# Turning keys and queries by transposing DMAs from SP instead of TensorE transposes and ScalarE copies, in a streaming retention encoder layer

## The chip, the cores and the metric

One Trainium2 chip (trn2), all 8 cores. Each core works on one prompt stream of 4,096 frames and one running stream of 16 frames, with the same weights and no traffic between cores. The metric is the device time of one execution in microseconds (us), that of the slowest core; lower is better.

## The reference

One layer in two halves, on `x` of 4096 x 1024 per core:

```
h   = RMSNorm(x);  p = h @ w_in -> q | k | v | g | B | C | hc      (7 groups, 512 columns each)
q, k = rotary(q), rotary(k) / sqrt(128)                            (4 heads of 128)
scores = q k^T * decay;  o = scores v + q S * decay                (S: state carried along the chunks)
ret = RMSNorm_head(o) * silu(g);  cnv = B * dwconv3(C * hc)
x   = x + RMSNorm(concat[ret, cnv] @ w_out)
h2  = RMSNorm(x);  f = (gelu(dwconv3(h2 @ w_up)) * (h2 @ w_gate)) @ w_down
x   = x + RMSNorm(f)
```

The scores contract over the 128 components of a head, so TensorE needs keys and queries with these components on the partitions. The rotary step leaves them with frames on the partitions, so each block of 128 frames has to be turned, 4 heads of 128 x 128 bf16 for the keys and 4 for the queries. The state update uses the keys as they are (`kte`, with the decay to the end of the chunk folded in), and the same decayed keys are the ones that are turned.

## The kernel before, in words

Stage 1 (projections, retention, short convolution, output projection) goes over `NT = 8` tiles of 512 frames, stage 2 (the feed-forward half) over the same 8 tiles again. This case is about stage 1, which takes the first 617 us.

**Slots.** A tile of stage 1 has 36 slots, each a group of 8 matmuls of 512 columns into one PSUM bank. Their order is written out in `order_of(t)`. From the second tile on: slots 0 to 7 are k0 v0 k1 v1 k2 v2 k3 v3 (the digit is the row block of 128 frames); then q0 hc0 q1 c0 q2 hc1 q3 c1 b0 hc2 c2 g0 b1 hc3 c3 g1 b2 g2 g3 b3 (slots 8 to 27), then the 8 slots of the output projection. `bank_of(t, n)` gives each slot its bank: from slot 10 on, slot n takes the bank of slot n-4, and TensorE first waits until that bank has been read (`freed`): a q or k bank by VectorE's `rotate` (line 743 and the two after it), v and hc banks by ScalarE, b and c banks by VectorE.

**Steps between slots.** Every engine walks through the same slots n = 0 to 35 in order and does what small tables give it at that n (each is `by_tile(first tile, later tiles)`). Nothing ties an engine to a slot but its semaphore waits, and each engine, the issuing queue of SP too, does its own list strictly in order. For the later tiles, ahead of slot n:

- TensorE: `KTR` (4, 7, 9, 10) turns kte of block 0 to 3, `QTR` (13, 15, 20, 21) turns q of block 0 to 3, `RTR` turns the retention output. All go through `head_turn` (line 428): 4 transposes into the one PSUM tile `pK`, after waiting that ScalarE has emptied it (`s_trc`). `SCO` (15, 20, 23, 27) are the scores of a block (line 552), `KVO` (17, 21, 24, 28) the state product (line 517) and the output of a block; it waits for `Pm`, the masked scores.
- ScalarE: `head_copy` (line 1097) copies `pK` to kT or qT at the same steps; `pre_square` (line 1061) at `NSQ` (1, 3, 9, 11) squares the four row blocks of the next tile, each from its `xa` buffer, and waits for the DMA that loads it.
- VectorE: `rms_a` (line 687) at `NRM` (3, 4, 9, 12) waits for those squares; `pre_scale` (line 695) at `NSC` (5, 7, 11, 15) writes the normed row block `hb`; in slots of k and q it does `rotate` and `turn_rows` (lines 743 to 752); `Pm` (line 815) at `PMS` (15, 20, 23, 26).
- GpSimd: kte (line 1354) one slot after each k slot, from the rotated keys; the power for the norm (line 1307); the casting DMAs of the feed-forward weights.
- SP issues DMAs: `load_x` (line 1447) at `XLD` (0, 1, 9, 11) loads the four `xa` blocks of the next tile, `turn_h` (line 1508) at `NTR` (9, 11, 16, 19) turns `hb` into the next `hT` by a transposing DMA of 128 x 1024, and from n = 18 on the closing of the first tile's rows, and the stores of the output projection at `FST` (30, 32, 34, 35).

At one step n, VectorE's `rms_a` at 9 stands after slot 9 and ahead of the rotation of q1 (slot 10); there are two `xa` buffers, so the load at n = 9 waits that `pre_scale` has read the block before.

Of the kernel before, what the change touches and what calls it, by code (L numbers as in the profile page):

```python
# [21 lines left out]
NT = 8  # L22
# [16 lines left out]
KTR = by_tile((4, 5, 6, 7), (4, 7, 9, 10))  # L39
# [115 lines left out]
    return 16 * ((u - parity) // 2 + 1)  # L155


def head_turns(t):
    return [(kind, s) for n in range(36) for kind, steps in (("k", KTR), ("q", QTR), ("r", RTR)) for s in range(4) if steps[t][s] == n]


TRK = [{e: i for i, e in enumerate(head_turns(t))} for t in range(NT)]


def build_program():
# [182 lines left out]
    with contextlib.ExitStack() as es:  # L348
# [70 lines left out]
        def _(e):  # L419
# [6 lines left out]
                x.then_inc(s_pT, 1)  # L426

            def head_turn(i, t, src):
                v = 12 * t + TRK[t]["kqr"[i // 4], i % 4]
                if v >= 1:  # L430
                    e.wait_ge(s_trc, v)
                for h in range(H):
                    x = e.transpose(out=pK[:, h * 128:(h + 1) * 128], in_=src[:, h * 128:(h + 1) * 128], identity=ident)
                x.then_inc(s_trk, 1)
# [63 lines left out]
            def extras(t, n):  # L498
                sample(t, n)
                if t == 0 and n == 6:  # L500
                    e.wait_ge(s_pTc, 4)
                    e.wait_ge(d_cst, 16 * 5)
                    e.transpose(out=PXf[:, 108:184], in_=T2[0:76, :], identity=ident_f[0:76, 0:76])
                    e.transpose(out=PXf[:, 0:108], in_=T1[0:108, :], identity=ident_f[0:108, 0:108]).then_inc(s_pT, 1)
                if n in KTR[t]:
                    s = KTR[t].index(n)
                    e.wait_ge(s_kte, 4 * t + s + 1)
                    head_turn(s, t, kte[:, s])
                if n in QTR[t]:
                    s = QTR[t].index(n)  # L510
                    e.wait_ge(s_qr, 8 * t + 4 + s + 1)
                    head_turn(4 + s, t, qrot[:, s])
                if n in KVO[t]:
                    s = KVO[t].index(n)
                    e.wait_ge(s_pm, 4 * t + s + 1)
                    for h in range(H):
                        x = e.matmul(R0[:, h * 128:(h + 1) * 128], lhsT=kte[:, s, h * 128:(h + 1) * 128], rhs=v_sb[:, s, h * 128:(h + 1) * 128], start=True, stop=True)
                    x.then_inc(s_kv, 1)
                    if 4 * t + s > 1:
                        e.wait_ge(s_retb, 4 * t + s - 1)  # L520
                    if t == 0 and s == 1:
                        e.wait_ge(s_pTc, 5)
                    if s == 0 and t == ST:
                        e.wait_ge(s_sdv, SD["gs"])
                    elif s == 0 and t == ST + 1:
                        e.wait_ge(s_sact, SA["rt"])
                    elif s == 0 and t == ST + 2:
                        e.wait_ge(s_ev, FIN_S + 1)
                    elif s == 0:
                        e.wait_ge(*freed(t, 9))  # L530
                    if 4 * t + s > 0:
                        e.wait_ge(s_S, 4 * t + s)
                    cu = (4 * t + s) % 2
                    for h in range(H):
                        e.matmul(OB[s % 2][:, h * 128:(h + 1) * 128], lhsT=Pm[:, h, :], rhs=v_sb[:, s, h * 128:(h + 1) * 128], start=True, stop=False)
                        x = e.matmul(OB[s % 2][:, h * 128:(h + 1) * 128], lhsT=qT[:, h, s * 128:(s + 1) * 128], rhs=S_bf[:, cu, h, :], start=False, stop=True)
                    x.then_inc(s_o, 1)
                if n in SCO[t]:
                    s = SCO[t].index(n)
                    e.wait_ge(s_trc, 12 * t + TRK[t]["q", s] + 1)  # L540
                    if s > 0:
                        e.wait_ge(s_Sh, 4 * t + s)
                    elif t == ST:
                        e.wait_ge(s_sact, SA["tr"])
                    elif t == ST + 1:
                        e.wait_ge(s_sdv, SD["mix"])
                    elif t == ST + 2:
                        e.wait_ge(s_ev, FIN_S + 1)
                    else:
                        e.wait_ge(*freed(t, 8))  # L550
                    for h in range(H):
                        x = e.matmul(R0[:, h * 128:(h + 1) * 128], lhsT=kT[:, h, s * 128:(s + 1) * 128], rhs=qT[:, h, s * 128:(s + 1) * 128], start=True, stop=True)
                    x.then_inc(s_sc, 1)
                if n in RTR[t]:
                    s = RTR[t].index(n)
                    e.wait_ge(s_retb, 4 * t + s + 1)
                    head_turn(8 + s, t, ret_b[:, s % 2])
# [5 lines left out]
            for t in range(NT):  # L563
                tb = t % 2
                for n, (kind, i) in enumerate(ORDER[t]):
# [20 lines left out]
                            x = e.matmul(out, lhsT=slab[:, SLAB[kind], k, i * 128:(i + 1) * 128], rhs=hT[:, tb, k, 0:512], start=(k == 0), stop=(k == 7))  # L586
                    else:
                        half = int(kind[1])
                        e.wait_ge(s_trc, 12 * t + TRK[t]["r", i] + 1)
                        if i == 0:  # L590
                            e.wait_ge(s_mix, 4 * t + 4)
                        if t == 0 and i == 0:
# [91 lines left out]
        def _(e):  # L684
# [117 lines left out]
            def extras(t, n):  # L802
# [27 lines left out]
                if n in RET[t]:  # L830
# [2 lines left out]
                    e.wait_ge(s_gs, w + 1)  # L833
                    e.wait_ge(s_rpw, w + 1)
                    if w >= 2:
                        e.wait_ge(s_trk, 12 * ((w - 2) // 4) + TRK[(w - 2) // 4]["r", (w - 2) % 4] + 1)
                    for h in range(H):
                        x = e.scalar_tensor_tensor(out=ret_b[:, s % 2, h * 128:(h + 1) * 128], in0=OB[s % 2][:, h * 128:(h + 1) * 128], scalar=st_r[:, w % 2, 8 + h:9 + h],
                                                   in1=gs[:, s, h * 128:(h + 1) * 128], op0=ALU.mult, op1=ALU.mult)
# [59 lines left out]
            for t in range(NT):  # L899
                for n, (kind, i) in enumerate(ORDER[t]):  # L900
# [3 lines left out]
                    if kind in ("k", "q"):  # L904
# [6 lines left out]
                        rotate(bank, 128, rot[:, 4 * t + i], rot_t[:, r % 2, 0], rot_t[:, r % 2, 1], s_rot)  # L911
                        if kind == "q":
                            e.wait_ge(s_kte, 4 * t + i + 1)
                        elif t > 0:
                            e.wait_ge(s_trk, 12 * (t - 1) + TRK[t - 1]["q", i] + 1)
                        e.wait_ge(s_rot, r + 1)
                        turn_rows(rot_t[:, r % 2, 0], rot_t[:, r % 2, 1], qrot[:, i]).then_inc(s_qr, 1)
                    elif kind == "g":
# [126 lines left out]
        def _(e):  # L1045
# [46 lines left out]
                    fin_square(y_unit(tt, s), DEC if s == 4 else 128)  # L1092

            def head_copy(i, t, dst):
                v = 12 * t + TRK[t]["kqr"[i // 4], i % 4]
                e.wait_ge(s_trk, v + 1)
                e.activation(out=dst, in_=pK.rearrange("p (h c) -> p h c", h=H), func=AF.Copy).then_inc(s_trc, 1)

# [29 lines left out]
            def extras(t, n):  # L1128
                closing(closing1, t, n, 0)
                sample(t, n)  # L1130
                if n in KTR[t]:
                    s = KTR[t].index(n)
                    head_copy(s, t, kT[:, :, s * 128:(s + 1) * 128])
                if n in QTR[t]:
                    s = QTR[t].index(n)
                    head_copy(4 + s, t, qT[:, :, s * 128:(s + 1) * 128])
                if n in RSQ[t]:
                    s = RSQ[t].index(n)
                    w = 4 * t + s
# [81 lines left out]
            def gelu(q):  # L1221
                if q >= 2:
                    e.wait_ge(s_am, q - 1)
                if q == 0:
                    e.wait_ge(s_trk, 12 * NT - 4)
                e.wait_ge(s_a2, q + 1)
                e.activation(out=gl[:, q % 2, :], in_=acc2[:, q % 2, :], func=AF.Gelu_apprx_tanh).then_inc(s_ge, 1)  # L1227

# [207 lines left out]
        def _(e):  # L1436
# [110 lines left out]
            for t in range(NT):  # L1547
                for n in range(36):
# [132 lines left out]
```

## Time and profile before

| | us |
|---|---|
| median of 3 runs | 1969.08 (1968.04 to 1970.44) |
| the profiled execution | 1966.46 |
| its span on the slowest core (core 3), first to last instruction | 1964.9 |
| spans of the 8 cores | 1954.2 to 1964.9 |
| TensorE busy, of that span | 1921.5 (98%) |
| VectorE, ScalarE, GpSimd busy | 1096.0, 827.8, 442.7 |

The profiled execution is 2.6 us below the median, and 1.6 us of it lie outside the span. "Busy" counts an engine's instructions from start to end with overlaps counted once; the matmul rows of a timeline therefore print a length (1.89 us for 8 matmuls) that is longer than the distance to the next row (1.73 us), because the last matmul of a group still runs when the next group starts. "Idle before" is in square brackets, with the instruction that ended it. A DMA's landing is counted from the start of its issue.

### The profile page before, as it was taken

What the parts mean: (1) busy time and instruction counts of PE and PEld (TensorE: products, weight loads), DVE (VectorE), ACT (ScalarE), POOL (GpSimd) and SP (SyncE); (2) the same over time, 40 slices, a digit from 0 to 9 for tenths busy, and PEclk for the clock granted to TensorE, in tenths of its full rate; (3) what the DMA queues carried; (4) which work ended last, traced back from release to release, by engine and by line L of the source; (5) the groups of instructions that cost most, each with busy time, mean ns of one, the idle gap of its engine ahead of it and who ended that gap; (6) DMA issues with size and microseconds to landing.
All of it is one profiled execution on the core that took longest, in us unless ns stands there. A gap on an engine that the chain in (4) does not pass through costs nothing.

```text
span 1964.9 us, 34377 instructions; the slowest of 8 cores (1954.2 to 1964.9 us)
## 1 busy us (share of the span) xinstructions
PE 1921.5 (98%) x10334; PEld 947.2 (48%) x10334; DVE 1096.0 (56%) x2069; ACT 827.8 (42%) x1699; POOL 442.7 (23%) x877
## 2 busy tenths in 40 slices
PE   6899999999999999999999999999999999999998
PEld 3444444544444444444787544444444444444444
DVE  7664655755744761772575177247527716733542
ACT  4553544544544541551463055135316504622431
POOL 3343433533432210220121022012102201200100
PEclk9999999999999999999999999999999999999999
DMA  9777676776788961783474167347427715733521
GB/s 175 164 154 134 93 165 136 132 172 138 137 159 283 305 210 54 234 239 101 151 238 149 67 212 236 105 146 250 147 102 242 225 65 188 231 128 108 152 84 66
DMA packets 148455, 318.30 MB, mean 162 GB/s; under 512 B 72664, under 2 KB 74528, under 8 KB 148272
## 3 DMA queue, kind: packets, MB, share of 16 engines
q1 hardware_dynamic: 138896, 282.54, 47.3%
q0 software_dynamic: 9376, 33.56, 12.2%
q8 instruction: 86, 1.41, 0.3%
q14 instruction: 97, 0.79, 0.2%
HBM read 281.64 MB, written 77.34 MB: 183 GB/s over the span
## 4 chain that ended last, share of the span: by engine, by line
PE 92%; DMA 4%; DVE 1%; ACT 1%; issue 1%; POOL 0%; DVEq 0%; SPq 0%; ACTq 0%; POOLq 0%
PE GA L638 14%; PE RR L638 14%; PE GB L638 12%; PE GB L660 11%; PE RR L660 6%; PE GA L660 6%; PE GA L581 4%; PE GB L581 4%; PE GA L586 4%; PE GB L586 4%; DMA f_d<-po 2%; PE GB L599 2%; PE GA L599 2%; PE GA L635 1%; PE PX L635 1%; PE RR L635 1%
## 5 line engine op out<-in xcount | busy, mean ns | idle before, releaser
L1007 DVE SCALAR_TENSOR_TENSOR yc<-tmp,cvec,yc 128x512 f32<-128x512 f32 x256 | 192.3, 751 | 250.6 <-ACT yc L1257 249.8
L638 PE MATMUL GA<-hT,slab 128*128 128x512 bf16 x1232 | 280.3, 381 | 0.0
L638 PE MATMUL RR<-hT,slab 128*128 128x512 bf16 x1232 | 278.5, 379 | 0.0
L638 PE MATMUL GB<-hT,slab 128*128 128x512 bf16 x1120 | 253.2, 379 | 0.0
L1412 POOL COPY tmp<-halo_f 128x2 f32<-128x2 f32 x256 | 123.5, 483 | 471.4 <-DVE yc L1011 471.4
L638 PEld LDWEIGHTS GA<-hT,slab 128*128 128x128 bf16 x1232 | 121.0, 98 | 146.7 <-issue 2.5
L1011 DVE SCALAR_TENSOR_TENSOR yc<-tmp,cvec,yc 128x512 f32<-128x512 f32 x256 | 190.3, 743 | 0.8
L638 PEld LDWEIGHTS RR<-hT,slab 128*128 128x128 bf16 x1232 | 120.5, 98 | 145.4
L954 DVE TENSOR_SCALAR st_y<-st_y 128x1 f32<-128x1 f32 (+1 forms) x32 | 4.9, 154 | 331.2 <-ACT junk L1237 331.2
L638 PEld LDWEIGHTS GB<-hT,slab 128*128 128x128 bf16 x1120 | 109.7, 98 | 132.1
L1227 ACT ACTIVATE qrot<-yc 128x512 bf16<-128x512 f32 x256 | 161.5, 631 | 15.9 <-DVE yc L1011 15.9
L1250 ACT ACTIVATE tmp<-GA 128x512 f32<-128x512 f32 x93 | 55.5, 597 | 156.1 <-PE GA L638 126.6
L1416 POOL TENSOR_TENSOR st_y<-st_y,small 128x1 f32<-128x1 f32 (+1 forms) x33 | 18.1, 548 | 456.1 <-DVE st_y L954 443.3
L581 PE MATMUL GA<-slab,hT 128*128 128x512 bf16 x456 | 109.8, 387 | 1.1 <-DMA slab<-w_in 1.1
L1250 ACT ACTIVATE tmp<-RR 128x512 f32<-128x512 f32 x93 | 55.5, 597 | 129.7 <-PE RR L638 110.3
L581 PE MATMUL GB<-slab,hT 128*128 128x512 bf16 x440 | 103.6, 381 | 0.0
L586 PE MATMUL GB<-hT,slab 128*128 128x512 bf16 x376 | 90.5, 384 | 0.0
L1237 ACT ACTIVATE junk<-GB 128x1024 bf16<-128x1024 f32 x14 | 14.3, 1023 | 169.8 <-PE GB L660 169.8
L586 PE MATMUL GA<-hT,slab 128*128 128x512 bf16 x360 | 85.0, 379 | 0.0
L1250 ACT ACTIVATE tmp<-GB 128x512 f32<-128x512 f32 x70 | 41.8, 597 | 95.3 <-PE GB L638 95.3
L1354 POOL TENSOR_TENSOR kte<-qrot,te_t 128x512 bf16<-128x512 bf16 x32 | 47.4, 1482 | 143.1 <-DVE qrot L752 125.2
L581 PEld LDWEIGHTS GA<-slab,hT 128*128 128x128 bf16 x456 | 43.9, 99 | 51.2 <-issue 5.3
(384 smaller groups left out, 3216.8 us busy)
## 6 DMA issues: line engine op xcount, KB each, us to landing
slab<-wug_d SPq DMA_DIRECT2D x256, 512.0 KB, 4.6
f_d<-po SPq DMA_DIRECT2D x32, 512.0 KB, 4.3
wug_d<-w_ug POOLq DMA_DIRECT2D x32, 512.0 KB, 7.0
xr<-xp SPq DMA_DIRECT2D x32, 512.0 KB, 6.9
x_d<-xr SPq DMA_DIRECT2D x32, 512.0 KB, 6.5
xr<-x_d SPq DMA_DIRECT2D x32, 512.0 KB, 4.2
yp<-xr SPq DMA_DIRECT2D x31, 512.0 KB, 2.6
xa<-xp SPq DMA_DIRECT2D x30, 512.0 KB, 5.6
```

The source lines that it names most:

```text
L581: x = e.matmul(out, lhsT=hT[:, tb, k, i * 128:(i + 1) * 128], rhs=slab[:, SLAB[kind], k, :], start=(k == 0), stop=(k == 7))
L586: x = e.matmul(out, lhsT=slab[:, SLAB[kind], k, i * 128:(i + 1) * 128], rhs=hT[:, tb, k, 0:512], start=(k == 0), stop=(k == 7))
L599: x = e.matmul(out, lhsT=lhs, rhs=slab[:, 7 + half, k, :], start=(k == 0), stop=(k == 7))
L635: x = e.matmul(out[:, 2 * lo:2 * lo + w], lhsT=wugv[:, q % NWUG, u, k, :], rhs=hT[:, t % 2, k, lo:lo + w], start=(k == 0), stop=(k == 7))
L638: x = e.matmul(pair[:, u * 512:(u + 1) * 512], lhsT=wugv[:, q % NWUG, u, k, :], rhs=hT[:, t % 2, k, 0:512], start=(k == 0), stop=(k == 7))
L660: x = e.matmul(pair[:, half * 512:(half + 1) * 512], lhsT=actv(c)[:, s * 128:(s + 1) * 128], rhs=wdv(half, c), start=(c == 0), stop=(c == 31))
L1007: e.scalar_tensor_tensor(out=a, in0=up[:, 1:513], scalar=fwc(c, 1), in1=a, op0=ALU.mult, op1=ALU.add).then_inc(s_a1, 1)
L1011: e.scalar_tensor_tensor(out=a, in0=up[:, 0:512], scalar=fwc(c, 0), in1=a, op0=ALU.mult, op1=ALU.add).then_inc(s_a2, 1)
L1227: e.activation(out=gl[:, q % 2, :], in_=acc2[:, q % 2, :], func=AF.Gelu_apprx_tanh).then_inc(s_ge, 1)
L1250: e.activation(out=by_half(t, up_sb[:, q % 2, 2:514]), in_=up_ap(t, c), func=AF.Copy).then_inc(s_cu, 1)
L1354: e.tensor_tensor(out=heads(kte[:, i]), in0=heads(qrot[:, i]), in1=te_t[:, 1, :].unsqueeze(2).broadcast_to([128, H, 128]), op=ALU.mult).th ...
L1412: e.tensor_copy(out=up_sb[:, q % 2, 0:2], in_=halo_f[:, c, :]).then_inc(s_hi, 1)
```

## The change

From the second tile on, the four key turns and the query turns of blocks 1 to 3 are no longer done by `head_turn` and `head_copy`, but by `dma_start_transpose` from SP, straight from kte and qrot to kT and qT. Query block 0 and the retention output are turned as before. `KDM` and `QDM` give the steps at which SP issues them; at a step they stand ahead of `load_x` and `turn_h`. TensorE waits for the DMA's semaphore ahead of the scores, VectorE ahead of writing the query buffer again.

```diff
+KDM = (3, 5, 7, 9)
+QDM = (None, 13, 15, 17)
+
+def by_dma(t, kind, s):
+    return t > 0 and (kind == "k" or (kind == "q" and s > 0))
...
 # TensorE, extras
-                if n in KTR[t]:
+                if t == 0 and n in KTR[t]:
                     s = KTR[t].index(n)
                     e.wait_ge(s_kte, 4 * t + s + 1)
                     head_turn(s, t, kte[:, s])
                 if n in QTR[t]:
                     s = QTR[t].index(n)
-                    e.wait_ge(s_qr, 8 * t + 4 + s + 1)
-                    head_turn(4 + s, t, qrot[:, s])
+                    if not by_dma(t, "q", s):
+                        e.wait_ge(s_qr, 8 * t + 4 + s + 1)
+                        head_turn(4 + s, t, qrot[:, s])
...
                 if n in SCO[t]:
                     s = SCO[t].index(n)
-                    e.wait_ge(s_trc, 12 * t + TRK[t]["q", s] + 1)
+                    if by_dma(t, "k", s):
+                        e.wait_ge(d_kT[s], 16 * t)
+                    if by_dma(t, "q", s):
+                        e.wait_ge(d_qT[s], 16 * t)
+                    else:
+                        e.wait_ge(s_trc, TRK[t, "q", s] + 1)
...
 # ScalarE, extras
-                if n in KTR[t]:
+                if t == 0 and n in KTR[t]:
                     s = KTR[t].index(n)
                     head_copy(s, t, kT[:, :, s * 128:(s + 1) * 128])
...
 # SP, ahead of load_x and turn_h of the same n
+                    for i in [i for i in range(4) if t > 0 and KDM[i] == n]:
+                        e.wait_ge(s_kte, 4 * t + i + 1)
+                        e.wait_ge(s_sc, 4 * (t - 1) + i + 1)
+                        e.dma_start_transpose(out=kT[:, :, i * 128:(i + 1) * 128], in_=kte[:, i]).then_inc(d_kT[i], 16)
+                    for i in [i for i in range(4) if t > 0 and QDM[i] == n]:
+                        e.wait_ge(s_qr, 8 * t + 4 + i + 1)
+                        e.wait_ge(s_slot, 36 * t)
+                        e.dma_start_transpose(out=qT[:, :, i * 128:(i + 1) * 128], in_=qrot[:, i]).then_inc(d_qT[i], 16)
                     if n in XLD[t] and t + 1 < NT:
                         load_x(pre_unit(t + 1, XLD[t].index(n)))
```

The count `TRK` of turns that go through `pK` is renumbered to the turns that are left.

## Rows read from the trace of the kernel before

**Rows 1.** Windows, tile 5 of stage 1 (us, busy by engine, TensorE clock, DMA share, GB/s).

```profile
401.85:475.78 73.93, 70.70 (x401) 34.76 (x400) 44.53 (x109) 35.19 (x84) 28.16 (x32) 0.98 0.72 149
```

**Rows 2.** Timeline, TensorE, tile 5: start us, us, instruction, idle before and releaser.

```profile
416.34 0.38 PE L433 MATMUL PX<-ident,kte 128*128 128x128 bf16 x4 [2.02 <-ACT kT L1097]
416.56 2.66 PE L581 MATMUL GB<-slab,hT 128*128 128x512 bf16 x8
419.01 2.85 PE L581 MATMUL RR<-slab,hT 128*128 128x512 bf16 x8
...
431.01 1.89 PE L581 MATMUL GA<-slab,hT 128*128 128x512 bf16 x8
...
436.63 0.39 PE L517 MATMUL RR<-v_sb,kte 128*128 128x128 bf16 x4
...
444.66 0.39 PE L433 MATMUL PX<-ident,qrot 128*128 128x128 bf16 x4
444.88 0.39 PE L517 MATMUL RR<-v_sb,kte 128*128 128x128 bf16 x4
```

**Rows 3.** Timeline, VectorE, tile 5: masked scores of row block 1.

```profile
444.05 0.68 DVE L815 TENSOR_TENSOR Pm<-RR,mask 128x512 bf16<-128x512 f32 x1
```

**Rows 4.** Timeline, GpSimd: kte of row block 3, tiles 1 to 6.

```profile
117.51 1.95 POOL L1354 TENSOR_TENSOR kte<-qrot,te_t 128x512 bf16<-128x512 bf16 x1 [0.61 <-DVE qrot L752]
...
194.01 3.20 POOL L1354 TENSOR_TENSOR kte<-qrot,te_t 128x512 bf16<-128x512 bf16 x1 [2.86 <-DVE qrot L752]
...
272.11 1.95 POOL L1354 TENSOR_TENSOR kte<-qrot,te_t 128x512 bf16<-128x512 bf16 x1 [2.36 <-DVE qrot L752]
...
346.54 1.95 POOL L1354 TENSOR_TENSOR kte<-qrot,te_t 128x512 bf16<-128x512 bf16 x1 [0.93 <-DVE qrot L752]
...
419.69 1.95 POOL L1354 TENSOR_TENSOR kte<-qrot,te_t 128x512 bf16<-128x512 bf16 x1 [0.59 <-DVE qrot L752]
...
491.90 1.95 POOL L1354 TENSOR_TENSOR kte<-qrot,te_t 128x512 bf16<-128x512 bf16 x1 [0.59 <-DVE qrot L752]
```

**Rows 5.** By tile xa, 417.5 to 421 us: the loads at steps 9 and 11.

```profile
L1447 SPq DMA_DIRECT2D xa<-xp x2: 328/330/333, 417.8 to 420.8; - x2
...
DMA to landing us min/median/max: 3.8/3.9/4.0
```

**Rows 6.** Timeline, ScalarE, tile 5: square at step 9.

```profile
424.41 1.05 ACT L1061 ACTIVATE junk<-xa 128x1024 bf16<-128x1024 f32 x1
```

**Rows 7.** Timeline, VectorE, tile 5, steps 9 to 15.

```profile
425.65 0.15 DVE L687 TENSOR_SCALAR st_a<-st_a 128x1 f32<-128x1 f32 x1 [1.72 <-ACT junk L1061]
...
431.40 0.15 DVE L687 TENSOR_SCALAR st_a<-st_a 128x1 f32<-128x1 f32 x1
433.00 0.69 DVE L743 TENSOR_TENSOR tmp<-GA,wx 128x512 bf16<-128x512 f32 x1 [1.46 <-PE GA L581]
...
435.07 0.68 DVE L815 TENSOR_TENSOR Pm<-RR,mask 128x512 bf16<-128x512 f32 x1
```

**Rows 8.** Timeline, SP's queue, tile 5: the transposing DMA at step 9.

```profile
418.24 1.22 SPq L1508 DMA_TRANSPOSE hT<-hb  x1
```

**Rows 9.** DMA issues: transposing DMAs of hb, count, median us to landing.

```profile
hT<-hb SPq DMA_TRANSPOSE x28, 4.6
```

**Rows 10.** Timeline, TensorE: state product of row block 0, tiles 1, 2, 3, 4, 6.

```profile
132.77 0.39 PE L517 MATMUL RR<-v_sb,kte 128*128 128x128 bf16 x4
...
212.57 0.39 PE L517 MATMUL RR<-v_sb,kte 128*128 128x128 bf16 x4
...
289.12 0.39 PE L517 MATMUL RR<-v_sb,kte 128*128 128x128 bf16 x4
...
362.78 0.39 PE L517 MATMUL RR<-v_sb,kte 128*128 128x128 bf16 x4
...
507.16 0.39 PE L517 MATMUL RR<-v_sb,kte 128*128 128x128 bf16 x4
```

**Rows 11.** Timeline, TensorE, tile 2: an idle time ahead of step 1.

```profile
175.37 1.89 PE L448 MATMUL RR<-slab,hT_s 128*16 128x512 bf16 x8 [1.10 <-ACT po L1072]
```

More of the change, by code:

```diff
@@ L155, in store_count @@
     return 16 * ((u - parity) // 2 + 1)
+KDM = (3, 5, 7, 9)
+QDM = (None, 13, 15, 17)
+def by_dma(t, kind, s):
+    return t > 0 and (kind == "k" or (kind == "q" and s > 0))
 def head_turns(t):
-    return [(kind, s) for n in range(36) for kind, steps in (("k", KTR), ("q", QTR), ("r", RTR)) for s in range(4) if steps[t][s] == n]
-TRK = [{e: i for i, e in enumerate(head_turns(t))} for t in range(NT)]
+    return [(t, kind, s) for n in range(36) for kind, steps in (("k", KTR), ("q", QTR), ("r", RTR)) for s in range(4) if steps[t][s] == n and not by_dma(t, kind, s)]
+TRK = {e: i for i, e in enumerate(e for t in range(NT) for e in head_turns(t))}
 def build_program():
@@ L383, in build_program @@
         d_out = sem("d_out")
+        d_kT = [sem("d_kT%d" % i) for i in range(4)]; d_qT = [sem("d_qT%d" % i) for i in range(4)]
         block = es.enter_context(nc.Block())
@@ L428, in head_turn @@
             def head_turn(i, t, src):
-                v = 12 * t + TRK[t]["kqr"[i // 4], i % 4]
+                v = TRK[t, "kqr"[i // 4], i % 4]
                 if v >= 1:
@@ L588, in _ @@
                         half = int(kind[1])
-                        e.wait_ge(s_trc, 12 * t + TRK[t]["r", i] + 1)
+                        e.wait_ge(s_trc, TRK[t, "r", i] + 1)
                         if i == 0:
@@ L835, in extras @@
                     if w >= 2:
[L836 removed]
+                        e.wait_ge(s_trk, TRK[(w - 2) // 4, "r", (w - 2) % 4] + 1)
                     for h in range(H):
@@ L913, in _ @@
                             e.wait_ge(s_kte, 4 * t + i + 1)
+                        elif t > 0 and by_dma(t - 1, "q", i):
+                            e.wait_ge(d_qT[i], 16 * (t - 1))
                         elif t > 0:
-                            e.wait_ge(s_trk, 12 * (t - 1) + TRK[t - 1]["q", i] + 1)
+                            e.wait_ge(s_trk, TRK[t - 1, "q", i] + 1)
                         e.wait_ge(s_rot, r + 1)
@@ L1094, in head_copy @@
             def head_copy(i, t, dst):
-                v = 12 * t + TRK[t]["kqr"[i // 4], i % 4]
+                v = TRK[t, "kqr"[i // 4], i % 4]
                 e.wait_ge(s_trk, v + 1)
@@ L1135, in extras @@
                     s = QTR[t].index(n)
-                    head_copy(4 + s, t, qT[:, :, s * 128:(s + 1) * 128])
+                    if not by_dma(t, "q", s):
+                        head_copy(4 + s, t, qT[:, :, s * 128:(s + 1) * 128])
                 if n in RSQ[t]:
@@ L1224, in gelu @@
                 if q == 0:
-                    e.wait_ge(s_trk, 12 * NT - 4)
+                    e.wait_ge(s_trk, TRK[NT - 1, "q", 0] + 1)
+                    for i in range(1, 4):
+                        e.wait_ge(d_qT[i], 16 * (NT - 1))
                 e.wait_ge(s_a2, q + 1)
```

## The prediction

> **What bounds the kernel now.** I first read the page: TensorE is busy for 98% of the span and the chain that ended last is nearly all matmuls, so time taken off TensorE in stage 1 should come off the end, unless something else is close behind. Then the windows by tile: tile 5 keeps TensorE busy for 70.7 of its 73.9 us, at a granted clock of 0.98, with DMA engines busy for 0.72 of it [rows 1]. Then TensorE's timeline inside a tile: its idle times are few, but there is one of 2.02 us in tile 5, ahead of key turn 1, which waited for ScalarE's copy of key turn 0; the two groups behind it print 2.66 and 2.85 us where a group prints 1.89, so 1.7 us more went to a lower clock [rows 2]. So the question is how close VectorE, ScalarE and the loads stand behind TensorE, for they walk the steps strictly in order.
>
> **What is removed.** Per tile from tile 1 on, 4 key turns and 3 query turns, 49 in all. A turn takes TensorE 0.22 us from its start to the next start, though its row prints 0.39 (444.66 to 444.88) [rows 2]. All of them are 49 x 0.22 = 10.9 us; the 49 ScalarE copies that go too are on an engine that is not the bound. As a sentence of its own: the Trainium skill (TensorE: Matmul & The Clock Gate, Part 4: PE-mode transpose) gives a 128 x 128 transpose about 275 ns in a kernel, by which the gain would be 54 us; here the rows show four of them in 0.22 us, and the rows decide.
>
> Query turns 2 and 3 stand right ahead of the scores and the state product of block 1. That product waits for Pm, and Pm of block 1 is done at 444.05 + 0.68 = 444.73, for a start at 444.88 [rows 2, 3]. Pm starts when VectorE is through with g0, which follows TensorE's slot 19 and not the turns. So their 0.44 us per tile turn into idle time: I take 0, with 3.1 us (7 x 0.44) as the other bound. What is left are 4 key turns and query turn 1: 1.11 us per tile, 7.8 us in 7 tiles.
>
> **What is added on SP.** Each tile gets 7 transposing DMAs of half the size. The third and last wait matters: at step 9 SP must now wait for kte of block 3, then issue its transpose, and only then the load of the third xa block. kte of block 3 ends, start plus length, at 119.46, 197.21, 274.06, 348.49, 421.64 and 493.85 in tiles 1 to 6 [rows 4]. In tile 5 the load went out at 417.8, which is 3.9 us earlier, and landed 3.8 us later [rows 5]. ScalarE squares this block at 424.41 [rows 6], some 3 us after it had landed: that slack is less than the delay. Behind the squares waits VectorE's rms_a of step 9 (425.65, idle until ScalarE), and behind that, in VectorE's order, the rotation of q1, the product of c0, pre_scale of step 11, the rotation of q2 (all without a gap up to 431.40), the rotation of q3 (433.00 to 435.07) and Pm of block 0 [rows 7]. TensorE waits for two of them: slot 14 needs q1's bank, the state product of block 0 needs Pm.
>
> **The new path.** From the end of kte of block 3:
> - wait and issue of its transpose, 0.7 us. Eight blocks of 128 columns issue in 1.22 us [rows 8], so four take half of it, an estimate.
> - landing of the load behind it, 4.6 us. Alone it takes 3.8 [rows 5]; all of a transpose of twice the size takes 4.6, issue to landing [rows 9]. The low bound is 3.8, the load not held at all; the high one 3.8 + 2.3 = 6.1, held by half of 4.6. I take 4.6, nearer to the low end, for the load at 420.8 was issued 2.6 us after such a transpose (418.24) and still landed in 4.0 [rows 5, 8].
> - squares to rms_a, 1.2 us (424.41 to 425.65) [rows 6, 7].
> - VectorE from rms_a to the end of q2's rotation, 5.8 us (425.65 to 431.40); q3's, 2.0 (433.00 to 435.07); Pm, 0.7 [rows 7].
>
> The sum is 15.0 us. Before, the state product of block 0 started at 132.77, 212.57, 289.12, 362.78 and 507.16 in tiles 1, 2, 3, 4 and 6 [rows 10], and at 436.63 in tile 5 [rows 2]. kte's end + 15.0 against these: +1.7, -0.4, -0.1, +0.7, 0.0 and +1.7 us for tiles 1 to 6, together +3.6. Without the load's delay each of these would be -1.1 and tile 5 would lose its idle time of 2.0 and the 1.7 of lower clock as well; all that goes back into two idle times, one ahead of slot 14, one ahead of the state product. Tile 7 has no xa loads and keeps -1.1. In sum +2.5 us, with all of the key turns' gain spent.
>
> **Edits that cost nothing.** The waits of the scores for kT and qT: keys of block 0 are issued right behind the loads of steps 0 and 1 and needed at step 15; q3's DMA is issued at step 17 and needed at step 27; a landing of the double size is 4.6 us [rows 9], under 3 steps. If that cover is gone, TensorE idles by the excess. turn_h of steps 9 and 11 goes out 4 to 5 us later, its landing is needed at the next tile. The loads of the closing (step 18) wait behind q3's transpose some 5 us longer and are used at step 21. In tile 7 the hT turns of step 15 and the first feed-forward weights wait for q2 and q3; they are needed by stage 2 alone, more than 18 steps on. GpSimd's power of step 9 slips with rms_a and is ready while VectorE rotates q1, ahead of pre_scale; nothing in stage 1 reads what the casting DMAs behind it write. VectorE's wait for qT ahead of the next tile's qrot is met long before.
>
> **A rule against the change.** Rows first: eight blocks turned and landed in 4.6 us [rows 9], beside other loads. The Trainium skill (VectorE: DVE Perf Modes, The three transpose paths) gives 1309 ns for a 128 x 128 block through the DMA crossbar against 390 ns on TensorE, and advises TensorE where PSUM is a possible destination; by that four blocks take 5.2 us. What such slowness would do here is the fourth rival.
>
> **The rivals.**
> 1. *The load is not what decides; the whole gain comes.* For: before, the third xa block had some 3 us of slack, and VectorE idles elsewhere. Against: SP is in order and kte of block 3 ends 3.9 us after the load had gone out. Time: 7.8 off, and 2.0 + 1.7 in tile 5, -11.5, so 1957.6. Chance 0.15.
> 2. *The new idle times lower TensorE's clock* (the side of slower). Place: slot 14 to 17 of each loaded tile. The new idle time of a tile is its difference plus the 1.1 of turns removed, 2.8 us in tiles 1 and 6 and 1.8 in tile 4, each in two pieces. An idle time of 1.10 us left the next group at 1.89 us [rows 11], the one of 2.02 cost 1.7 [rows 2]. It decides if the pieces of these tiles count as the latter. Price 3 x 1.7 = 5.1, in all six tiles 10.2: 1976.7, up to 1982. Chance 0.17.
> 3. *The change does not move TensorE's path at all*: the turns filled time in which it would wait anyway, and the load is hidden. For: that is so for query turns 2 and 3 [rows 3]. Against: key turns stand between groups with no idle time. Time 1969.1. Chance 0.08.
> 4. *The transpose holds the queue for its full landing*: the load lands 3.8 + 4.6 = 8.4 us after issue, 3.8 more than taken, in six tiles 23 us: 1994. Against: the load at 420.8 landed in 4.0 [rows 5]. Chance 0.05.
>
> **How the numbers follow.** The forecast, chance 0.55, is the trade: +2.5 us. On the profiled execution's own 1966.46 us that is 1969.0; this execution is 2.6 under the median of the runs, 1969.08, so against the median I say 1971.6. Its own range: the landing at 3.8 takes 0.8 from each of six tiles (-4.8), the query turns up to 3.1 more, so -5.4, 1963.7; the landing at 6.1 adds 9, 1980.6. The range given, 1962 to 1982, takes in rivals 2 and 3 and leaves out 1 and 4, 0.20. A measurement of this kernel tells some 0.2% (3.9 us) from no change. Of the 0.55, 0.04 falls below -3.9, 0.33 within, 0.18 above. Faster: 0.15 + 0.04 = 0.19. Same: 0.33 + 0.08 = 0.41. Slower: 0.18 + 0.17 + 0.05 = 0.40.
>
> **What would show it.** On the timeline of tiles 1 to 6: SP's load of step 9 right behind the last key transpose, at kte's end + 0.7; ScalarE idle for xa at step 9, VectorE idle at rms_a; TensorE idle ahead of slot 14 with the releaser rotate (VectorE, tmp) and ahead of line 517 with the releaser Pm; state product at kte's end + 15. Tile 7 1.1 us shorter. The prediction is wrong if the load of step 9 lands before ScalarE wants it (rival 1), if the load lands over 6 us after its issue (rival 4), or if groups after slot 14 print 2.4 us and more (rival 2). It is also wrong if kte of block 3 ends at another distance from its tile's start, or if a score waits for kT or qT.

## The result and the profile after

The changed kernel takes **1999.32 us** (median; 1996.47 to 2021.03) beside 1969.76 for the kernel before on the same chip: ratio 1.0178, 95% interval [1.0137, 1.022]. It is some 30 us slower; the forecast was 1971.6 in 1962 to 1982. On some chips the cores of one die ran at a lower granted clock, those of the kernel before too; where that was so, cores 4 to 7 alone are compared below, and x1 to x4 have no timed ratio.

The page after, profiled execution of 2000.37 us, slowest core 5. The line numbers of the changed kernel lie 9 to 20 above those of before: state product L527, Pm L830, rotation L758 to L767, rms_a L702, square L1078, kte L1374, xa's load L1467, key and query transposes L1582 and L1586, hT from h_d L1555, slot 28's gate product L614.

```profile
span 1998.8 us, 33967 instructions; the slowest of 8 cores (1986.1 to 1998.8 us)
...
PE 1923.6 (96%) x10138; PEld 938.8 (47%) x10138; DVE 1096.1 (55%) x2069; ACT 804.6 (40%) x1650; POOL 440.4 (22%) x877
...
PE 81%; DMA 8%; DVE 3%; issue 3%; ACT 2%; SPq 1%; POOL 1%; DVEq 0%; ACTq 0%; POOLq 0%
```

In the last line, the chain that ended last, DMA now has 8% (4% before) and TensorE 81% (92% before). Which transfer, the waits tell (tiles 1 to 6, core 5; engine, line, waited for: us, times, longest). Two views of before first, ScalarE and TensorE:

```profile
ACT junk L1061 <- DMA xa<-xp: 22.4, 8, 5.7
```
```profile
PE RR L517 <- DVE Pm L815: 3.8, 5, 0.9
```

and the same of after, with SP's:

```profile
ACT junk L1078 <- DMA xa<-xp: 68.4, 19, 7.0
```
```profile
PE RR L527 <- DVE Pm L830: 18.6, 15, 3.9
PE GA L596 <- DVE tmp L760: 6.6, 2, 3.5
PE GB L596 <- DVE tmp L760: 4.5, 2, 3.2
```
```profile
SPq L1580 <- POOL kte L1374: 60.0, 20, 6.8
...
SPq L1584 <- DVE qrot L767: 37.2, 12, 4.0
```

SP waits for kte, the square for the xa block that SP then loads, and TensorE for what VectorE makes behind the square. The chain of the forecast in tile 5, against [rows 4 to 7], starts with kte of block 3, its transpose and the load (GpSimd's timeline, then SP's queue by tiles kT and xa, with the landing):

```profile
435.81 1.95 POOL L1374 TENSOR_TENSOR kte<-qrot,te_t 128x512 bf16<-128x512 bf16 x1 [0.59 <-DVE qrot L767]
```
```profile
L1582 SPq DMA_TRANSPOSE kT<-kte x1: 1224/1224/1224, 437.9 to 437.9; - x1
...
DMA to landing us min/median/max: 2.5/2.5/2.5
```
```profile
439.21 0.51 SPq L1467 DMA_DIRECT2D xa<-xp  x1
```
```profile
DMA to landing us min/median/max: 5.0/5.0/5.0
```

then ScalarE, VectorE and TensorE (start, us, idle before and its releaser):

```profile
444.43 1.06 ACT L1078 ACTIVATE junk<-xa 128x1024 bf16<-128x1024 f32 x1 [6.66 <-DMA xa<-xp]
```
```profile
445.68 0.15 DVE L702 TENSOR_SCALAR st_a<-st_a 128x1 f32<-128x1 f32 x1 [6.96 <-ACT junk L1078]
...
451.18 1.35 DVE L767 TENSOR_TENSOR qrot<-tmp 128x256 bf16<-128x256 bf16 x1
452.45 0.14 DVE L702 TENSOR_SCALAR st_a<-st_a 128x1 f32<-128x1 f32 x1
...
454.37 0.68 DVE L830 TENSOR_TENSOR Pm<-RR,mask 128x512 bf16<-128x512 f32 x1
```
```profile
447.35 2.70 PE L596 MATMUL GA<-slab,hT 128*128 128x512 bf16 x8 [3.15 <-DVE tmp L760]
449.85 0.63 PE L567 MATMUL RR<-qT,kT 128*128 128x128 bf16 x4
450.28 2.59 PE L601 MATMUL GA<-hT,slab 128*128 128x512 bf16 x8
452.71 1.89 PE L601 MATMUL GB<-hT,slab 128*128 128x512 bf16 x8
455.20 0.38 PE L527 MATMUL RR<-v_sb,kte 128*128 128x128 bf16 x4 [0.60 <-DVE Pm L830]
```

From kte's end, 437.76, to the state product, 455.20, it is 17.44 us: 1.45 to the load, 5.03 landing, 1.44 to rms_a, 6.77 to the end of q2's rotation (452.45), 1.92 to Pm, 0.83 for Pm. The forecast had 15.0. Core 5 is the slowest of the eight and this tile is above their mean, which is 16.9.

**Where the time went.** Let a tile run from the start of its predecessor's slot 28 (the first gate product out of qT and slab) to the start of its own. Tile 7 on core 5 after is 635.75 - 561.10 = 74.65 us:

```profile
561.10 1.02 PE L614 MATMUL GA<-slab,qT 128*128 128x512 bf16 x4 [0.69 <-DVE z L948]
```
```profile
635.75 1.02 PE L614 MATMUL GB<-slab,qT 128*128 128x512 bf16 x4 [0.34 <-DVE z L948]
```

These starts, kte's ends and the state products, taken from the timelines of every core and averaged, give this table (us; A: from the end of kte of block 3 to the state product of block 0, mean of tiles 1 to 6; tile 7: its length; rest: from its slot 28 to the end of the span; mean: of the cores' spans):

| kernel | cores | mean | tiles 1 to 6 | A | tile 7 | rest |
|---|---|---|---|---|---|---|
| before | 0-7 | 1959.8 | 440.2 | 14.2 | 69.8 | 1362.4 |
| before | 4-7 | 1957.8 | 438.4 | 14.2 | 69.8 | 1362.5 |
| after | 0-7 | 1992.7 | 464.6 | 16.9 | 75.7 | 1364.3 |
| after | 4-7 | 1992.1 | 465.3 | 17.0 | 73.2 | 1365.6 |
| x1_loads_first | 4-7 | 1966.2 | 438.6 | 13.6 | 77.4 | 1362.7 |
| x2_tile7_tensor | 4-7 | 1977.8 | 458.5 | 16.8 | 69.7 | 1362.0 |
| x3_keys_only | 4-7 | 1981.9 | 455.8 | 16.7 | 68.9 | 1370.0 |
| x4_wait_only | 4-7 | 1976.1 | 449.4 | 15.5 | 69.8 | 1369.8 |
| y1_loads_first_tile7 | 0-7 | 1960.7 | 441.4 | 13.9 | 69.7 | 1362.7 |
| y2_casts_late | 0-7 | 1999.2 | 460.0 | 16.7 | 68.6 | 1384.0 |
| y3_wait_block2 | 4-7 | 1971.8 | 442.1 | 14.2 | 69.8 | 1372.1 |
| y4_keys_loads_first | 4-7 | 1964.6 | 437.5 | 13.7 | 68.9 | 1370.9 |
| z1_keys_tiles1to6 | 0-7 | 1956.8 | 437.1 | 13.6 | 69.9 | 1362.8 |
| z2_step9_load_first | 0-7 | 1966.0 | 439.9 | 13.9 | 75.0 | 1363.9 |
| z3_wait_then_load | 0-7 | 1972.7 | 447.7 | 15.2 | 75.1 | 1363.0 |
| z4_queries_tiles1to6 | 0-7 | 1959.3 | 440.0 | 14.1 | 69.8 | 1362.5 |

So the 33 us on the mean span are 24.3 in tiles 1 to 6, 5.9 in tile 7, 1.9 behind it and 0.8 ahead of tile 1. Of the 24.3, A has 16.4 (6 x 2.7), the part from state product to slot 28 6.6, the part ahead of kte 1.2. The expectations below take tile 1 from the first gate product that starts after 90 us, which is a later slot; their figures for tiles 1 to 6 are 3 to 4.5 us smaller for that reason.

TensorE's own time in tiles 1 to 6, mean of all eight cores, splits the same loss another way (us):

| kernel | busy | idle |
|---|---|---|
| before | 429.6 | 10.6 |
| after | 430.5 | 34.1 |
| y2_casts_late | 427.9 | 32.1 |
| z3_wait_then_load | 424.0 | 23.6 |
| y1_loads_first_tile7 | 422.9 | 18.5 |
| z2_step9_load_first | 422.6 | 17.3 |
| z4_queries_tiles1to6 | 426.3 | 13.7 |
| z1_keys_tiles1to6 | 424.8 | 12.4 |

How far two profiles of the same instructions differ can be read from x2 and y2, which change nothing in tiles 1 to 6: these take 458.5 us (cores 4 to 7) and 460.0 us there, and 464.6 or 465.3 in the changed kernel. Single cores lie between 458.7 and 473.7 us (after) and between 438.0 and 445.1 (before). Differences of a few us between two kernels of the table are therefore not told as effects.

### The profile page after: what moved, and what is told of

Same layout as the page of the kernel before. It is cut to its first block, busy times and chain, and to the rows that moved or that the text cites. A ratio compares the mean times of both kernels' runs of the same rounds, so it can differ in the third digit from the quotient of the medians.

```text
span 1998.8 us, 33967 instructions; the slowest of 8 cores (1986.1 to 1998.8 us)
## 1 busy us (share of the span) xinstructions
PE 1923.6 (96%) x10138; PEld 938.8 (47%) x10138; DVE 1096.1 (55%) x2069; ACT 804.6 (40%) x1650; POOL 440.4 (22%) x877
## 3 DMA queue, kind: packets, MB, share of 16 engines
q0 software_dynamic: 9376, 33.56, 12.3%
## 4 chain that ended last, share of the span: by engine, by line
PE 81%; DMA 8%; DVE 3%; issue 3%; ACT 2%; SPq 1%; POOL 1%; DVEq 0%; ACTq 0%; POOLq 0%
PE GA L653 13%; PE RR L653 13%; PE GB L653 12%; PE GB L675 10%; PE RR L675 6%; PE GA L675 6%; DMA xa<-xp 3%; PE GB L596 2%; DMA f_d<-po 2%; PE GA L596 2%; PE GB L601 2%; PE GB L614 2%; PE GA L601 2%; PE GB L650 1%; PE GA L650 1%
## 5 line engine op out<-in xcount | busy, mean ns | idle before, releaser
L653 PE MATMUL GB<-hT,slab 128*128 128x512 bf16 x1120 | 253.2, 379 | 0.0
L601 PE MATMUL GB<-hT,slab 128*128 128x512 bf16 x376 | 96.4, 402 | 0.0
L1374 POOL TENSOR_TENSOR kte<-qrot,te_t 128x512 bf16<-128x512 bf16 x32 | 46.5, 1452 | 143.4 <-DVE qrot L767 133.6
```

The source lines that it names most:

```text
L653: x = e.matmul(pair[:, u * 512:(u + 1) * 512], lhsT=wugv[:, q % NWUG, u, k, :], rhs=hT[:, t % 2, k, 0:512], start=(k == 0), stop=(k == 7))
L1374: e.tensor_tensor(out=heads(kte[:, i]), in0=heads(qrot[:, i]), in1=te_t[:, 1, :].unsqueeze(2).broadcast_to([128, H, 128]), op=ALU.mult).th ...
```

## Experiments

**x1_loads_first.** The change, with each step's transposes behind the step's load and hT transposes:

```diff
+if n in XLD[t] and t + 1 < NT: load_x(...)
+if n in NTR[t] and t + 1 < NT: turn_h(...)
 for i in [...KDM[i] == n]: ... dma_start_transpose(out=kT...)
 for i in [...QDM[i] == n]: ... dma_start_transpose(out=qT...)
-if n in XLD[t] and t + 1 < NT: load_x(...)
-if n in NTR[t] and t + 1 < NT: turn_h(...)
```

> The changed kernel with the transposes of a step moved behind load_x and turn_h of that step, nothing else. Theory A (the load of step 9 is late: it waits for kte of block 3, for 1.2 us of issue of the transpose, and lands behind it; 14.5 us in tiles 1 to 6, and 10 us in tile 7 have another cause): the load goes out 4 us earlier, TensorE's idle times ahead of slot 14 vanish, the state product of block 0 comes 14 us or less behind kte of block 3 instead of 17; 15 to 20 us off, 1979 to 1984 us, tile 7 as slow as before. Rival B (the transposing traffic slows every DMA, wherever it stands): the load still lands over 5 us after its issue and little is won, 1992 or more.

Measured: mean span 1966.2 against 1992.1, more than the 15 to 20 us expected; tiles 1 to 6 fall from 465.3 to 438.6, beside 438.4 before; tile 7 stays bad, 77.4. With the order in SP's queue the whole loss of tiles 1 to 6 is gone.

**x4_wait_only.** The kernel before, with SP's wait alone:

```diff
+if t > 0 and n == 9: e.wait_ge(s_kte, 4 * t + 4)
 if n in XLD[t] and t + 1 < NT: load_x(...)
```

> The kernel before, no transpose moved; SP only waits at step 9 of tiles 1 to 7 for kte of block 3 before it issues the load. Theory A: the wait alone leaves a landing of 3.8 us, so the state product of block 0 comes at kte's end + 13.6, against 13.3 to 15.4 before: 0 to 3 us slower, 1970 to 1973 us. The rest of the loss is the transpose's issue (1.2 us) and the longer landing. Rival D (the wait is all of it): 12 us or more slower, 1982.

Measured: 1976.1, 18 us over before, far more than a wait that only delays one load by some 3.9 us [rows 4, 5] was to cost. Tiles 1 to 6 take 11.0 more, A is 15.5 where I expected 13.6, and ScalarE's wait for xa in tiles 1 to 6, core 5, grows from 22.4 us to:

```profile
ACT junk L1061 <- DMA xa<-xp: 50.7, 18, 6.9
```

The other 7.3 us are in the rest, behind tile 7, which has no xa load. There the wait stands ahead of stage 2's hT transposes, and GpSimd's casts of the last weights go out first. SP's queue on core 7, tile hT, tile 7:

```profile
L1535 SPq DMA_TRANSPOSE hT<-h_d x4: 1548/2470/22007, 567.5 to 594.6; - x4
...
DMA to landing us min/median/max: 5.1/17.2/27.4
```

Before, on core 5, the four went out at 545.0 to 549.4, ahead of the casts (553.1 and later), and landed in 3.6 to 4.6 us. Now one held its queue for 22.0 us, the slabs behind it went out late, and TensorE idled in stage 2.

**x3_keys_only.** Queries back on TensorE in all tiles: `return t > 0 and kind == "k"`.

> Only the keys by transposing DMA, all queries on TensorE. Theory A: tiles 1 to 6 stay as slow as in the changed kernel, since it is the last key transpose that holds the load; in tile 7 the key transposes of blocks 2 and 3 landed 26 and 29 us after issue, so the scores of block 2 wait in place of those of block 1; 1990 to 1999 us. Rival C (the query transposes with their waits on SP are what costs): near 1970 us.

Measured: 1981.9, below the 1990 to 1999 expected. Tiles 1 to 6 at 455.8, A 16.7, nearly the 458.5 and 16.8 of x2, which turns both kinds by DMA there. A stall in tile 7 did not come: it takes 68.9, for on core 7 the last keys had landed by 601.2, and the score that wanted them started at 602.67. The late hT transposes cost 7.5 us in the rest instead, as with the wait alone; y4 shows the same (1370.9).

**x2_tile7_tensor.** All turns of tile 7 back on TensorE: `return 0 < t < NT - 1 and (...)`.

> The changed kernel, but tile 7 turns keys and queries on TensorE as in the kernel before. Theory A (in tile 7 the transposes of q1 stands in the same DMA engines behind two 1 MB casting DMAs of GpSimd; TensorE waited 9.4 us for it): the last tile of stage 1 is 9 to 11 us shorter, 1988 to 1990 us, tiles 1 to 6 unchanged. Rival B (the time of tile 7 is lost to something else, hT's turns or the first feed-forward weights, which now go out later): no gain, or one below 3 us.

Measured: tile 7 at 69.7 and the rest at 1362.0, as before; tiles 1 to 6 stay slow, at 458.5. The two losses are separate. Tile 7 gave 3.5 us here (6.0 on all eight cores) and not the 9 to 11 expected, a number that rested on the wait of 9.4 us on core 3. What tile 7 met in the changed kernel, on core 3 (TensorE's timeline; then SP's queue by tile qT, and GpSimd's casts by tiles wug_d and wd_d):

```profile
610.98 0.58 PE L567 MATMUL RR<-qT,kT 128*128 128x128 bf16 x4 [9.42 <-DMA qT<-qrot]
```
```profile
L1586 SPq DMA_TRANSPOSE qT<-qrot x2: 9908/9924/9941, 587.1 to 597.1; - x2
...
DMA to landing us min/median/max: 14.1/18.9/23.6
```
```profile
L1332 POOL DMA_DIRECT2D wug_d<-w_ug x2: 532/534/537, 581.8 to 593.9; - x2
...
DMA to landing us min/median/max: 15.9/20.6/25.3
```
```profile
L1337 POOL DMA_DIRECT2D wd_d<-w_down x2: 595/625/655, 577.7 to 581.2; - x2
...
DMA to landing us min/median/max: 13.5/16.8/20.1
```

The transposes for the scores are in flight with the casts, take 14 to 24 us to land instead of a few; these two hold SP for 9.9 us each, and block 1's score waits 9.42 us.

**y2_casts_late.** The change, with tile 7's casts moved from steps 6 and 9 (down) and UGC[:2] (up and gate) to 24, 30 and 26, 28, and load_down(6) from step 22 of tile 7 into stage 2. It asks whether the casts are what slows the transposes.

> The changed kernel with all transposes, but the four casting DMAs of GpSimd in tile 7 go out at steps 24, 26, 28 and 30 in place of 6, 9, 12 and 15, and the one load on SP that reads such a cast moves to stage 2; all work is kept. Theory A2 (q1's transpose stands behind these casts): it lands within 3 to 6 us, TensorE does not wait for it, tile 7 is 8 to 10 us shorter than in the changed kernel; in all 20 us slower than before instead of 30. Rival E (the transposes hold each other up, three keys, three queries and four hT turns on one queue): the wait stays.

Measured: ratio 1.0186 [1.0166, 1.0207], no gain in all, but the question is answered. Tile qT on SP's queue, tile 7, core 7:

```profile
L1586 SPq DMA_TRANSPOSE qT<-qrot x3: 1173/1175/1175, 574.8 to 586.6; - x3
...
DMA to landing us min/median/max: 2.4/2.4/2.5
```

The transposes land in 2.4 us, the wait of the score is gone and tile 7 takes 68.6, 1.2 less than before, where the forecast had -1.1. But the casts now collide with tile 7's stores to f_d (tile f_d, SP), ScalarE waits for a store, and TensorE for ScalarE:

```profile
L1472 SPq DMA_DIRECT2D f_d<-po x2: 326/326/326, 612.8 to 616.5; - x2
...
DMA to landing us min/median/max: 26.9/28.2/29.6
```
```profile
643.72 5.61 PE L653 MATMUL RR<-hT,slab 128*128 128x512 bf16 x16 [17.93 <-ACT po L1089]
```

This gave 21.6 us in the rest, more than tile 7 had lost. So the casts are what slows the transposes, and this later place for them is worse.

**y1_loads_first_tile7.** x1 and x2 together.

> Both repairs: the transposes of a step behind its load and turn_h, and tile 7 turned by TensorE. Theory A2 (two separate causes, the late load of step 9 in tiles 1 to 6, about 22 us, and the query transposes of tile 7 behind GpSimd's casting DMAs, about 10 us): against the kernel before 2 to 5 us faster, since 5 turns of 0.22 us are gone in each of 6 tiles. Rival B (the transposing traffic costs by itself): slower than the kernel before by 3 us or more.

Measured: 0.9996 [0.9985, 1.0007], no difference where I expected 2 to 5 us; tiles 1 to 6 at 441.4. The removed turns took 6.7 us off TensorE's busy time and 7.9 came back as idle time. Its wait for Pm in tiles 1 to 7, core 3:

```profile
PE RR L527 <- DVE Pm L830: 10.6, 14, 3.7
```

**y3_wait_block2.** As x4, but for kte of block 2: `e.wait_ge(s_kte, 4 * t + 3)`.

> The kernel before; SP waits at step 9 for kte of block 2 in place of block 3. kte of block 2 ends 3 us earlier, about when the load went out before. Theory A2 (the load has a slack of about 3 us and every us past it reaches TensorE): within 3 us of the kernel before. Rival F (any wait of SP for GpSimd's kte at this step costs, however early): some 15 us slower, as with block 3.

Measured on cores 4 to 7: tiles 1 to 6 at 442.1, A at 14.2, the same as before, and 9.6 us more in the rest. A wait that is met some 3 us earlier leaves A alone; that tile 7's hT transposes go out behind the casts is as in x4 (on core 7 they landed in up to 31.8 us). In all it is 14 us slower, near the rival's 15, but not in the rival's place. The 3.7 us more in tiles 1 to 6 lie ahead of kte (207.0 against 203.4 us), and the other four cores of the kernel before have 207.5 there, so they can't be told from no effect. The timed ratio, 1.0122 [1.0031, 1.0213], is too wide to say more.

**y4_keys_loads_first.** x1's order, keys only, tile 7 too.

> Keys alone by transposing DMA, in all tiles from 1 on, behind the load and turn_h of the step; all queries on TensorE. Theory A2: 4 turns of 0.22 us gone in 7 tiles, no wait in tile 7 (with keys alone its transposes landed in time): 2 to 6 us faster than the kernel before. Rival B: slower by 3 us or more.

Measured: cores 4 to 7 have 437.5 in tiles 1 to 6, 68.9 in tile 7, 1370.9 in the rest, 6.8 us slower in all where I expected 2 to 6 faster; the timed ratio, 1.0154 [1.0129, 1.0178], is that of cores 2 and 3, which took 1993 and 1996 us. Tile 7's keys gain 0.9 us and lose 8.4 behind it.

**z2_step9_load_first.** The change with one exchange at one step:

```diff
+if n in XLD[t] and t + 1 < NT and n == 9: load_x(...)
 for i in [...KDM[i] == n]: ... dma_start_transpose(out=kT...)
 for i in [...QDM[i] == n]: ... dma_start_transpose(out=qT...)
-if n in XLD[t] and t + 1 < NT: load_x(...)
+if n in XLD[t] and t + 1 < NT and n != 9: load_x(...)
```

> The change, with one exchange: at step 9 alone x's load stands ahead of the wait for kte of block 3 and its transpose; all other steps as changed, tile 7 too. Theory of the prediction (only step 9's wait matters, in tiles 1 to 6): tile 1 falls from 72.5 to about 67 us and tiles 2 to 6 from 389.2 to 369 to 372; tile 7 stays at 70 to 80; the whole is 1975 to 1982 us. Rival (the waits for rotated queries at steps 13, 15 and 17, and those at 3, 5 and 7, hold loads, stores or hT transposes too): tiles 2 to 6 take 375 to 389 us and the whole is 1983 to 1998.

Measured: 1.0045 [1.0031, 1.0059]; tiles 1 to 6 439.9, as before, with tile 7 at 75.0. The exchange at step 9 takes back the whole loss of tiles 1 to 6. The other transposes are not free for that: the removed turns take TensorE's busy time from 429.6 to 422.6 us, and the idle time rises from 10.6 to 17.3, so nothing of the turns is left at the end.

**z3_wait_then_load.** x1's order, with x4's wait ahead of step 9's load.

> All transposes behind the load and the hT transposes of their step, but in tiles 1 to 7 SP waits at step 9 for kte of block 3 ahead of the load, as the change does. It leaves of the change at that place only the wait, not the transpose's 1.2 us of issue and its 2.6 us of transfer ahead of the load. If the wait is the greater part: tiles 1 to 6 take 10 to 14 us more than with the loads first (67.9 and 367.7 us there), so about 446 to 450 in all, as the wait alone did in the kernel before (445.5), and the other 12 to 16 of the change's 462 are the transpose's issue and transfer ahead of the load. If the wait nearly does it all once the transposes are there: 455 to 462. Tile 7 takes 74 to 81 as it did with the loads first.

Measured: tiles 1 to 6 447.7 (447.5 on cores 4 to 7, against 438.6 of x1), A 15.2. The wait makes 8.9 us, less than the 10 to 14 expected. What the transpose between it and the load adds depends on the profile that it is taken from: 16.9 us against the changed kernel's 464.6, 12.3 against the 460.0 of y2, which has the same tiles 1 to 6. In A alone, which differs less between profiles, it goes from 13.9 (z2) over 15.2 to 16.7 (y2) or 16.9: 1.3 a tile for the wait, 1.5 to 1.7 for the transpose. So each has a part of much the same size, and neither does it alone. The ratio, 1.0143 [1.0072, 1.0214], is of few runs.

**z1_keys_tiles1to6.** Keys alone, tiles 1 to 6, x1's order: `return 0 < t < NT - 1 and kind == "k"`.

> Keys alone turned by DMA, in tiles 1 to 6 alone, each transpose behind the load or the hT transposes of its step; all queries and tile 7 on TensorE. Theory (order in the SP queue, and tile 7's casts): with the keys alone behind the loads, tiles 2 to 6 took 366.8 us (mean of 8 cores, slot 28 to slot 28) against 369.4 before, and tile 7 on TensorE takes 69.8 with a rest of 1362.5 behind it, as before; so the span is 2 to 4 us under before, the ratio 0.9980 to 0.9990. Rival: what the turns gave in those tiles was chance between executions, and the ratio is 0.9995 to 1.0005.

Measured: **0.9983 [0.9974, 0.9993]**, 1961.51 us beside 1965.42, as expected and the one version that beats both kernels, by under 4 us. Its page:

```profile
span 1961.7 us, 34012 instructions; the slowest of 8 cores (1952.5 to 1961.7 us)
...
PE 1906.3 (97%) x10062; PEld 941.4 (48%) x10238; DVE 1099.6 (56%) x2069; ACT 816.2 (42%) x1675; POOL 441.1 (22%) x877
```

Tiles 1 to 6 take 3.1 us less than before. 24 key turns at 0.22 us are 5.3 us, so over half of it arrives: busy time falls by 4.8 us and idle time rises by 1.8.

**z4_queries_tiles1to6.** The queries alone in the same way.

> The other half by itself: queries of blocks 1 to 3 turned by DMA in tiles 1 to 6, behind the load or hT transposes of their step; all keys and tile 7 on TensorE. The prediction gave query turns 2 and 3 nothing (Pm of block 1 is late next) and query turn 1 0.22 us a tile: by it the span is 1.3 us under before, ratio 0.9990 to 1.0000. Rival (the queries' transposes cost): with keys and queries by DMA tiles 1 to 6 took 437.5 us (mean of 8 cores), with the keys alone 433.4, so the queries cost 4 us; then tiles 1 to 6 take 438 to 442 against 436.5 before, and the ratio is 1.0005 to 1.0025.

Measured: 0.9997 [0.9987, 1.0007], tiles 1 to 6 at 440.0, beside 440.2 before. The queries by DMA gain nothing that can be told and, alone, cost nothing: the rival falls. TensorE's busy time is 3.3 us less and its idle time 3.1 more, which is what the forecast said of query turns 2 and 3. Keys and queries together (y1, 441.4) are 4 us worse than keys alone (437.1), though. TensorE is idle there for 18.5 us against 12.4, most of it ahead of the state products (9.2 against 5.3 us for Pm) and of a slot that waits for a rotated bank (2.5 against 0.3). The xa loads' median landing is 5.0 us with the keys alone (page of z1) and 5.5 with both (page of y1); that the slower loads make those 4 us was not tried.

## Why the prediction was wrong

**Right: the place.** Step 9's load behind kte of block 3, then square, rms_a, VectorE's row of work, slot 14 and Pm, with the idle times where the forecast put them (6.66 on ScalarE, 6.96 on VectorE, 3.15 and 0.60 on TensorE). z2 shows that with this one step put right the loss of tiles 1 to 6 is gone. Right, too, that query turns gain next to nothing (z4), and that tile 7 with the transposes unhindered is 1.1 us shorter (y2: 1.2).

**Wrong: the price of the new path, 15.0 us, and thus the trade.** A came out at 16.9 in the mean, so its sum over six tiles rose by 16.4 us instead of 3.6. Of these 12.8 us, 11.5 are the terms (1.9 a tile) and 1.3 that the forecast compared with core 3 alone, where A was 14.4 before, and not 14.2. By terms, in tile 5:
- "wait and issue 0.7" was 1.45. I halved the issue time with the size, and that was an estimate; the transpose of four blocks issues in 1.22 us, no less than one of eight [rows 8].
- "landing 4.6" was 5.03, inside its bounds. It was built up from a load that landed in 3.8; the median landing of xa in tiles 1 to 6 of the kernel before is 5.1 (core 3), as long as here.
- "squares to rms_a 1.2" held, 1.25; another 0.19 lies between the landing and the square's start, 1.44 in all.
- "VectorE 5.8, 2.0, 0.7" was 6.77, 1.92, 0.83. L767 took 1.35 us where others take 0.28, while GpSimd's sum of yc ran from 451.06 to 452.38:

```profile
451.06 1.32 POOL L1384 TENSOR_TENSOR yc<-yc,xr 128x512 f32<-128x512 f32 x1 [3.83 <-ACT xr L1180]
```

I took VectorE's times from a stretch in which GpSimd stood otherwise. No term is off by more than 1 us, but all except q3's rotation (1.92 for 2.0) are to the same side, and each counts six times: the sum was made where no slack was left, as a difference of two numbers of 15.

**Wrong: nothing behind the state product.** The forecast ended there. VectorE, 7 us late, meets the rest of its work late too: TensorE waited 15 times for Pm on core 5, not 5, and this part grew by 6.6 us (3.7 in y2, with the same instructions). Not all of it is the late load's: with the load in time it is still 2.5 to 2.8 us longer than before (y1, z2). In tile 5 the third such wait is the largest:

```profile
474.01 0.58 PE L527 MATMUL RR<-v_sb,kte 128*128 128x128 bf16 x4 [3.93 <-DVE Pm L830]
```
```profile
468.36 1.06 ACT L1096 ACTIVATE junk<-xr 128x1024 bf16<-128x1024 f32 x1 [4.44 <-DMA xr<-f_d]
```

ScalarE waits there for the closing's load, which SP issued at 458.0 behind q3's transpose of 455.45, and which took 10.2 us to land. I had named this load and given it step 21 as cover; in this tile the cover was gone.

**Wrong: "edits that cost nothing" in tile 7.** The cover for the scores' waits was a landing of 4.6 us, the median of hT transposes [rows 9]. A cast as such does not break it: on the eight cores of the kernel before, 96 of the 208 hT transposes of tiles 1 to 6 go out with one 0.5 MB cast of the up and gate weights in flight, and land in 4.5 us in the median like the others. None goes out beside a 1 MB cast of the down weights (wd_d). In tile 7 of the changed kernel the keys of blocks 2 and 3 and the queries of blocks 1 and 2 do, on every core, with up to two further casts, and these 32 took 12 to 29 us. Whether the size of that cast or the number at once decides was not tried. Tile 7 became 5.9 us longer where I had -1.1; a score that waits for qT was named as a sign of being wrong, and it came. The claim that nothing in stage 1 reads what the casts write was true and beside the point: what they shared was the DMA engines. x2 and y2 show both sides of it.

**The rivals.** Rivals 1 and 3 (gain, no effect) ask for the load not to decide; it does. Rival 2, the clock, took part, at the price that it named: behind slot 14's idle time of 3.15 us two groups print 2.70 and 2.59 us where 1.89 is usual, and from 447.35 to 452.70 us the granted clock is 0.68 in the mean, so a part of that stretch ran at the lower level, 1.2 GHz. Over tiles 1 to 6 TensorE's busy time is 430.5 us in the changed kernel and 422.6 in z2, which has the same instructions there; so 7.9 us went into slower matmuls (5.3 in y2), and the rival had 5.1 to 10.2. Not all of it is loss: in tile 5 the path through Pm was longer still (0.60 us of idle time left). The forecast itself had nothing for it. Rival 4, 1994, came nearest in its number and not in its reason: it has the load land 8.4 us after issue, held by a transpose's full landing; it landed in 5.0. The Trainium skill (VectorE: DVE Perf Modes, The three transpose paths) has 1309 ns for one 128 x 128 block by DMA, by which four blocks would take an estimated 5.2 us. In tiles 1 to 6 of core 5 the keys' transposes landed in 2.6 us in the median and the queries' in 6.5. With the same transposes behind the loads the loss of tiles 1 to 6 was gone (x1), so their length was not what turned against the change.

**Still open:** the 4 us between keys alone and keys with queries, if they are real, for the intervals of the two ratios overlap; why the profile of the changed kernel is some 5 us slower in tiles 1 to 6 than y2's with the same instructions; and what part of the 12 to 17 us that a transpose ahead of the load costs is its issue and what its transfer.

## What to carry over

A transfer put into an in-order queue is priced by what it stands ahead of: put it behind the loads of its step, and make sure that its wait is met before the next load is due (here the one exchange at step 9 brought the ratio from 1.0178 to 1.0045). If the forecast is a difference of two long paths, add the spread of every term to one side before you call it a trade. And take a landing time only from transfers that go out in the same company: here those beside a 0.5 MB cast landed as usual, and those beside a 1 MB cast were another case.

## What the hardware showed

- A transposing DMA of four blocks of 128 columns took SP 1.17 us or more to issue (median 1.19 for keys, 1.20 for queries, up to 2.6 in tiles 1 to 6), one of eight 1.22 or more [rows 8]: half the size did not halve the issue. Their shortest landings are 2.4 and 3.0 us; in tiles 1 to 6 of core 5 the medians are 2.6 (keys), 6.5 (queries) and 5.8 (hT).
- Issued while a 1 MB casting DMA of GpSimd was in flight, alone or with others, four transposing DMAs of tile 7 landed in 14 to 29 us on core 3 (keys issued at 577.9 and 581.4: 25.7 and 28.9) and in 12 to 28 on the others, and the two of queries held SP's queue for 9.9 us each; with the casts elsewhere (y2, core 7) the queries' landed in 2.4 and held it for 1.17. In x4 one held it for 22.0. Beside one 0.5 MB cast, in tiles 1 to 6 of the kernel before, transposing DMAs landed in 3.1 to 6.9 us, much as without (3.0 to 7.5).
- A bf16 sum of VectorE (L767) took 1.35 us instead of 0.28 beside GpSimd's sum of 128x512 f32. In the kernel before, the 56 such sums that lay for over half of their time beside one of GpSimd's took 0.47 to 0.58 us. The rows show the two together, no run took GpSimd's away.
